# Operands of the split matmuls begin at multiples of 256 bytes, and a head's y replaces silu(z) in place

## The diff under test

x's two split tiles get rows of 1216 floats (4864 bytes) in place of 1168 (4672 bytes); unused tiles ("before_w", "before_x", "after_x") and a smaller filler shift what lies behind them. y_s and the parts of w_o are written into x's rows from column 16 on, where the live tokens begin, and no longer from column 0. The 4.5 KB tile `ot` goes: the product with silu(z) is written over silu(z) for each unit of 128 prompt rows straight from PSUM, and only the samples' o keeps a tile (`ob`). For this the first third of z's sigmoid moves from the end of the head before to the head itself, after the wait for the y store.

```
+X_ROW = 1216
...
         state = c.sb(ctx, "state_turned", [P, KC, 2 * NB])
+        c.sb(ctx, "before_w", [P, 40])
         w = WeightTiles(c, ctx, "w", 2, 4)
...
-            c.sb(conv, "room_for_w3", [P, 1000])
+            c.sb(conv, "room_for_w3", [P, 960])
...
-                sp.dma_start(d["ys"][bass.ds(h, 1)].rearrange("o p n -> (o p) n"), ot[:, :]).then_inc(y_stored, 16)
+                sp.dma_start(d["ys"][bass.ds(h, 1)].rearrange("o p n -> (o p) n"), zs[:, :]).then_inc(y_stored, 16)
...
-                        pool.tensor_tensor(c.xl[:, k, 0:LIVE], y_again[:, (k % 2) * LIVE:(k % 2 + 1) * LIVE],
-                                           c.xh[:, k, 0:LIVE].bitcast(F32), ALU.subtract).then_inc(yl_ok, 1)
+                        pool.tensor_tensor(c.xl[:, k, META:TOK], y_again[:, (k % 2) * LIVE:(k % 2 + 1) * LIVE],
+                                           c.xh[:, k, META:TOK].bitcast(F32), ALU.subtract).then_inc(yl_ok, 1)
...
-            act.activation(ot[:, SEQ:LIVE].rearrange("p (c s j) -> p c s j", s=2, j=DS)[:, :, s, :],
+            act.activation(ob[:, :].rearrange("p (c s j) -> p c s j", s=2, j=DS)[:, :, s, :],
...
-            act.activation(c.xh[:, k, 0:LIVE], src, ACT.Copy).then_inc(yh_ok, 1)
+            act.activation(c.xh[:, k, META:TOK], src, ACT.Copy).then_inc(yh_ok, 1)
...
+            if h:
+                act.wait_ge(y_stored, 16 * h + 16)
+            z_sigmoid(h, 0, z_bank(h, par, 0))
             z_sigmoid(h, 1, z_bank(h, par, 1))
...
                 turned(("x", TILES - 1))
-                act.wait_ge(y_ok, h + 1)
-                z_sigmoid(h + 1, 0, proj_bank(h, par, 1 + TILES))
             else:
                 for n, (a, e) in enumerate(LIVE_CHUNKS):
-                    act.wait_ge(y_ok, HEADS + n)
-                    act.activation(c.xh[:, HEADS - 1, a:e], ot[:, a:e], ACT.Copy).then_inc(yh_ok, 1)
+                    if n == 2:
+                        act.wait_ge(y_ok, HEADS)
+                    else:
+                        act.wait_ge(o_out, PROMPT_UNITS * h + 1 + PROMPT_UNITS - 3 * n)
+                    act.activation(c.xh[:, HEADS - 1, META + a:META + e], zs[:, a:e], ACT.Copy).then_inc(yh_ok, 1)
...
-                dve.wait_ge(y_stored, 16 * h + 16)
+                dve.wait_ge(proj_out, z_bank(h, h % 2, 2)[0] + 1 + 2)
             a = ORDER[u] * P
             dve.wait_ge(pv_ok, NGROUPS * h + groups_before(u + 1) + 2)
-            dve.tensor_copy(ot[:, a:a + P], c.bank_o[:, 0:P]).then_inc(o_out, 1)
+            dve.tensor_tensor(zs[:, a:a + P], c.bank_o[:, 0:P], zs[:, a:a + P], ALU.mult).then_inc(o_out, 1)
...
-            for a, e in [(0, LIVE)] if nxt else LIVE_CHUNKS:
-                dve.tensor_tensor(ot[:, a:e], zs[:, a:e], ot[:, a:e], ALU.mult).then_inc(y_ok, 1)
+            dve.tensor_tensor(zs[:, SEQ:LIVE], ob[:, :], zs[:, SEQ:LIVE], ALU.mult).then_inc(y_ok, 1)
...
-        return c.xh[:, kt, half * HALF:(half + 1) * HALF], c.xl[:, kt, half * HALF:(half + 1) * HALF]
+        a = META + half * HALF
+        return c.xh[:, kt, a:a + HALF], c.xl[:, kt, a:a + HALF]
...
-                    out, y = so_banks[3 * s + n][:, 0:b - a], x_moving(c, a, b)
+                    out, y = so_banks[3 * s + n][:, 0:b - a], x_moving(c, META + a, META + b)
...
-        b.ot = c.sb(ctx, "o_turned", [P, LIVE])
-        b.zs = c.sb(ctx, "silu_z", [P, LIVE])
-        b.vc = [c.sb(ctx, "cache_v_rows", [P, 2, QUADS, P])]
+        b.ob = c.sb(ctx, "o_samples_turned", [P, P])
+        b.zs = c.sb(ctx, "silu_z_then_y", [P, LIVE])
+        b.vc = [c.sb(ctx, name, [P, 2, QUADS, P]) for name in ("cache_v_rows", "cache_v_rows_2")]
...
-            b.vc.append(c.sb(rest, "cache_v_rows_2", [P, 2, QUADS, P]))
...
-        c.xh = c.sb(ctx, "x_hi", [P, KC, TOK], F32R)
-        c.xl = c.sb(ctx, "x_lo", [P, KC, TOK], F32R)
+        c.sb(ctx, "before_x", [P, 64])
+        c.xh = c.sb(ctx, "x_hi", [P, KC, X_ROW], F32R)
+        c.xl = c.sb(ctx, "x_lo", [P, KC, X_ROW], F32R)
         c.xm = c.sb(ctx, "x_meta", [P, KC, META])
+        c.sb(ctx, "after_x", [P, 16])
```

More of the change, by code:

```diff
@@ L822, in attention @@
     at_meta = buf.at_meta
-    qbd, ot, zs, os = buf.qbd, buf.ot, buf.zs, buf.os
+    qbd, ob, zs, os = buf.qbd, buf.ob, buf.zs, buf.os
     w3_flat = w3[:, :, :].rearrange("p k e -> p (k e)")
@@ L1498, in scalar @@
         copy_rows(0, TILES - 1, (TILES - 1, c.bank_t[(TILES - 1) % 2]))
-        z_sigmoid(0, 0, (TILES - 1, c.bank_p[(TILES - 1) % 2]))
         all_heads(act, head)
@@ L1602, in head @@
                     dve.wait_ge(yh_ok, HEADS + n)
-                    dve.tensor_tensor(c.xl[:, HEADS - 1, a:e], ot[:, a:e], c.xh[:, HEADS - 1, a:e].bitcast(F32),
-                                      ALU.subtract).then_inc(y_last_ok, 1)
+                    dve.tensor_tensor(c.xl[:, HEADS - 1, META + a:META + e], zs[:, a:e],
+                                      c.xh[:, HEADS - 1, META + a:META + e].bitcast(F32), ALU.subtract).then_inc(y_last_ok, 1)
         dve.sem_inc(proj_out, 2)
```

## The program it belongs to

```
xn = rmsnorm(x);  B, C, h, z_c, q, k, v, z_s, g_c, g_s = split(xn @ w_in + b_in)
y_c = silu(z_c) * (B * causal_depthwise_conv3(C * h))
q, k = per-head rmsnorm;  z = q.k / sqrt(d)                  # 8 heads of 128
A[t,s] = sigmoid(z[t,s]) * prod_{s<j<t} (1 - sigmoid(z[t,j]))  # strictly s < t
y_s = silu(z_s) * sum_s A[t,s] v_s
m = sigmoid(g_c) * (y_c @ w_conv_o) + sigmoid(g_s) * (y_s @ w_sb_o)
out = x + m @ w_o
```

## Where the time went without the edit

| | |
|---|---|
| time, median of 3 runs | 1674.54 us (1672.89 to 1676.75) |
| the profiled execution's own time | 1674.89 us |
| its span in the profile | 1673.1 us |
| mean granted TensorE clock | 0.997 |
| TensorE busy (PE) | 1641.0 us, 98%, 10565 matmuls |
| weight loads (PEld, beside PE) | 1550.9 us, 93% |
| VectorE busy (DVE) | 584.1 us, 35% |
| ScalarE busy (ACT) | 511.7 us, 31% |
| GpSimd busy (POOL) | 375.8 us, 22% |
| chain that ended last | PE 91%, DMA 4% |

### One profiled run, no edit

The page is one execution under the profiler, slowest core; times in us unless marked ns, Lnnn a source line. Parts: engine busy times, 40 slices in busy tenths (PEclk is TensorE's granted clock), DMA queues, the critical chain, the costliest instruction groups (busy, mean ns, idle before and its releaser), DMA issues.

```text
span 1673.1 us, 26662 instructions
## 1 busy us (share of the span) xinstructions
PE 1641.0 (98%) x10565; PEld 1550.9 (93%) x10565; DVE 584.1 (35%) x960; ACT 511.7 (31%) x1217; POOL 375.8 (22%) x348
## 2 busy tenths in 40 slices
PE   8999999999999999999999999999999999799999
PEld 7999999999999999999989898998989898799977
DVE  5333234333300000035444444535353534555211
ACT  6112222112112111224443443434343534522300
POOL 3212121112122122223131212121221212612400
PEclk9999999999999999999999999999999999999999
DMA  5111111011422222343242424233342236643422
GB/s 168 39 38 50 38 38 50 26 49 38 122 98 81 79 78 81 96 127 91 68 117 71 117 64 135 65 100 100 89 108 76 62 91 219 187 146 123 154 101 101
DMA packets 218457, 154.02 MB, mean 92 GB/s; under 512 B 8695, under 2 KB 204359, under 8 KB 218109
## 3 DMA queue, kind: packets, MB, share of 16 engines
q1 hardware_dynamic: 218364, 152.73, 30.6%
HBM read 120.45 MB, written 32.25 MB: 91 GB/s over the span
## 4 chain that ended last, share of the span: by engine, by line
PE 91%; DMA 4%; SPq 1%; ACT 1%; DVE 1%; issue 1%; POOL 1%; ACTq 0%; DVEq 0%; POOLq 0%
PE bank_p L73 17%; PE bank_p L74 16%; PE bank_p L75 16%; PE bank_o L1240 4%; PE bank_z L1186 4%; PE bank_z L74 3%; PE bank_z L73 3%; PE bank_z L75 3%; PE bank_s L73 3%; PE bank_s L74 3%; PE bank_s L75 3%; PE bank_t L1227 2%; PE bank_o L74 2%; PE bank_o L73 2%; PE bank_o L75 2%; DMA out_k_prompt<-qk_rows 2%
## 5 line engine op out<-in xcount | busy, mean ns | idle before, releaser
L73 PE MATMUL bank_p<-x_hi,w_hi 128*128 128x384 f32 (+1 forms) x768 | 262.5, 342 | 0.7 <-ACT c_part L524 0.7
L75 PE MATMUL bank_p<-x_hi,w_lo 128*128 128x384 f32 (+1 forms) x768 | 260.8, 340 | 0.0
L74 PE MATMUL bank_p<-x_lo,w_hi 128*128 128x384 f32 (+1 forms) x768 | 260.6, 339 | 0.0
L156 POOL TENSOR_TENSOR w_lo<-w_raw,w_hi 128x1024 fp32r<-128x1024 f32 x56 | 139.7, 2494 | 525.5 <-ACT w_hi L151 525.5
L73 PE MATMUL bank_p<-wqkv_hi,x_hi 128*128 128x384 f32 x576 | 200.0, 347 | 0.0
L75 PE MATMUL bank_p<-wqkv_hi,x_lo 128*128 128x384 f32 x576 | 194.0, 337 | 0.0
L74 PE MATMUL bank_p<-wqkv_lo,x_hi 128*128 128x384 f32 x576 | 193.7, 336 | 0.0
L73 PEld LDWEIGHTS bank_p<-x_hi,w_hi 128*128 128x128 f32 x768 | 144.7, 188 | 2.7 <-DVE conv_out L662 1.6
L75 PEld LDWEIGHTS bank_p<-x_hi,w_lo 128*128 128x128 f32 x768 | 144.5, 188 | 0.0
L74 PEld LDWEIGHTS bank_p<-x_lo,w_hi 128*128 128x128 f32 x768 | 144.3, 188 | 0.0
L1544 DVE TENSOR_TENSOR_SCAN one_minus_beta<-one_minus_beta 128x1040 f32<-128x1040 f32 (+8 forms) x72 | 116.8, 1623 | 35.1 <-ACT one_minus_beta L1361 35.0
(11 more groups left out here) (306 smaller groups left out, 3361.5 us busy)
## 6 DMA issues: line engine op xcount, KB each, us to landing
w_raw<-in_w_in SPq DMA_DIRECT2D x48, 512.0 KB, 3.7
cache_k_rows<-in_cache_k SPq DMA_DIRECT2D x64, 256.0 KB, 3.8
cache_v_rows<-in_cache_v SPq DMA_DIRECT2D x64, 256.0 KB, 4.6
wqkv_raw<-in_w_in SPq DMA_DIRECT2D x24, 512.0 KB, 5.3
m_part_scratch<-gates_out SPq DMA_DIRECT2D x8, 576.0 KB, 2.8
gate_scratch<-gates_out SPq DMA_DIRECT2D x8, 576.0 KB, 2.8
gate_s<-gate_scratch SPq DMA_DIRECT2D x8, 576.0 KB, 4.0
m_part<-m_part_scratch SPq DMA_DIRECT2D x8, 576.0 KB, 5.1
```

Of the source, the lines that this page charges most:

```text
L73: pe.matmul(out, lh(k), rh(k), start=k == 0, stop=False)
L74: pe.matmul(out, lh(k), rl(k), start=False, stop=False)
L75: mm = pe.matmul(out, ll(k), rh(k), start=False, stop=k == KC - 1)
L156: pool.tensor_tensor(self.lo[:, s, :, :], self.raw[:, s, :, :], self.hi[:, s, :, :].bitcast(F32), ALU.subtract).then_inc(self.lo_ok, 1)
```

## On the chip

Change in run time: -0.65%.

The changed kernel takes 1662.42 us (median of 6 runs, 1659.85 to 1667.02) against 1674.88 us for the kernel before in the same comparison: ratio 0.9935, interval 0.9921 to 0.9948, about 0.65% faster. The medians lie 12.5 us apart; the interval of the ratio stands for 8.7 to 13.2 us. The forecast was 1623 us with a range of 1575 to 1660 us; the direction was right, the size four times too large.

What follows compares the result with a forecast made beforehand. The prediction took TensorE to bound the kernel, with matmuls over 98% of the span. Its one gain, 51 us from closer matmul spacing, with nothing from vector work or earlier y stores, gave 1623 us, range 1575 to 1660.

Steps and rivals of the forecast that it cites:

- That TensorE's spacing is what moves the end: Whole kernel: matmuls cover 98% of the span, so closer matmul spacing on TensorE can shorten it.
- the granted clock: TensorE throughout the kernel: claimed to run at full clock in every slice.
- 7,344 matmuls at 7 ns each, 51 us: All stages, convolution to output: aligning both operands saves 7 ns a matmul, 51 us; 22 us at 3 ns, 95 at 13.
- The overhead: Convolution stage: 384-column matmuls start 176.4 ns apart against an estimated 160 ns, so about 16 ns is overhead.
- The spread between the worst and the best row (6 ns): Output stage: weight rows take 232, 233 and 228 ns a matmul, so the moving operand's place is worth up to 6 ns.
- A little for the weights: Small unsized addition within the 7 ns a matmul, for weights that lie off 256-byte multiples.
- That the convolution stage showed no pattern, and would still gain: Convolution stage: no row-to-row pattern seen, but weights off 256-byte multiples in every product, so alignment should help.
- The case for slower: Heads: alignment gives nothing; first z sigmoid waits for y store, 2.8 us in seven heads, 20 us, 1694 us; slower 0.06.
- the shorter vector work: Heads: dropping one full-width vector multiply per head gains nothing, since it lies beside a busy TensorE.

## Looking back

### Why the prediction was wrong in size

**The main cause of the 12.5 us.** In every split product but those of 400 columns, the operand that streams and the operand that is loaded as weights now begin at the same place modulo 256 bytes, and the matmuls follow each other more closely: where x streams, 173.3 ns in place of 175 to 177 for 384 columns, and 226.7 in place of 227 to 233 for 512. What the runs show to count is the distance between the two starts. With everything moved up by 128 bytes together, so that both operands began elsewhere but still alike, the kernel kept the gain and took 1663.0 us; with x alone moved by 128 bytes it took 1675.9 us. With x's row pitch put back alone, so that the distance steps by 64 bytes from row to row, it took 1673.4 us.

The forecast had the cost in each operand's own place off a multiple of 256 bytes. That the change gained although this was not the cause was luck: putting both operands on multiples also brings their distance to 0.

**That TensorE's spacing is what moves the end** was right: the busy time of TensorE fell by 10.3 us of the span's 12.7. The other 2.4 us are shorter waits of TensorE, mostly for the q and k rows from VectorE. These waits also shrank in a variant that lost the whole gain, so they are not shown to be the change's work, and VectorE's work does not lie wholly beside a busy TensorE, as the forecast took it to. Nor was the granted clock full throughout, as the forecast also had it: for 10.2 us between the heads and the merge of the kernel before, it was 0.50.

**The failed step is the term "7,344 matmuls at 7 ns each, 51 us".** It measured 1.4 ns each in TensorE's busy time (10.3 us over 7,344), and 1.7 ns if the waits are put on it as well (12.7 us), for three reasons.

- The overhead was taken as mostly removable: 384 columns, one a cycle at 2.4 GHz, are 160 ns, so 16 of the 176 ns were called overhead, up to 13 of them to be had. Of it 13.3 ns stay even in the products with distance 0: 173.3 ns is the time of 416 columns for 384 columns of work, the steps in a steady product are all 173 or 174 ns, and no stream of 384 columns settled clearly lower in any of the seven traces. Each of these matmuls has a weight load of its own beside it. The Trainium skill, "TensorE: Matmul & The Clock Gate", section "Back-to-back issue gap", gives 2.5 ns above the columns for an isolated gap and says that a stream of weight loads and matmuls is set by both; an estimate from its formula is 162.5 ns, and this stream never comes near that.
- The spread between the worst and the best row (6 ns) was taken as the gain of all. The best rows had nothing to gain: the fastest output block of the kernel before, 5.46 us, is within 0.02 us of the 5.44 us that blocks take now, and the four kinds of row averaged 5.54 us, 4 ns a matmul and not 6. In the other stages less was lost still: about 3 ns where x streams in the convolution, 1.8 ns where it streams in the gates, nothing in the products with y_c, which ran at 173.3 ns before the change as well, and almost nothing in the qkv products (mean spacing 174.3 ns before, 174.2 after, waits left out).
- "A little for the weights" was added because the weights were off 256-byte multiples. With x's rows right and the weights left 32 bytes off, the convolution ran at 173.3 ns all the same: there the weights cost nothing for where they begin.

The trace of before also held a bound that the forecast did not use. The products with y_c had both operands off multiples of 256, at places that never change, and already the lower spacing of 173.3 ns. Taken as the best to be had, it bounds the gain near 23 us, an estimate (176.4 less 173.3 ns, times 7,344).

**That the convolution stage showed no pattern, and would still gain**, was right for the wrong reason. The forecast put the loss on the weights; with x's rows right and the weights as they were, it was gone. The distance changes from row to row there too, and steps of 171 to 180 ns stand side by side in one product. Why no pattern by row comes of it is open: gains and losses that run on from one matmul into the next would fit, but that is not shown.

**The case for slower**, that the first z sigmoid would wait for the y store, did not come about. The changed kernel's timeline around one head's end:

```profile
1020.98 0.28 DVE L1601 TENSOR_TENSOR silu_z_then_y<-o_samples_turned,silu_z_then_y 128x128 f32<-128x128 f32 x1
1021.29 0.33 SPq L1026 DMA_DIRECT2D y_s_scratch<-silu_z_then_y  x1
...
1024.06 3.05 ACT L915 ACTIVATE wqkv_hi<-wqkv_raw 128x768 fp32r<-128x768 f32 x4
...
1027.00 0.58 ACT L1421 ACTIVATE silu_z_then_y<-bank_p,bias_turned 128x384 f32<-128x384 f32 x1
```

The store goes out 5.7 us before the sigmoid, and ScalarE is splitting weights until then; it shows no wait. The same holds for the other heads: ScalarE waited ahead of 16 of the 24 z sigmoids, each time for TensorE. With this half of the change alone the kernel took 1675.1 us against 1673.7 us before (medians; the ratio of the comparison is 1.0001, with an interval of 0.9989 to 1.0012), so the shorter vector work was worth nothing that could be measured either, as forecast.

**What stays open.** Why the distance costs is not shown. The Trainium skill, "TensorE: Matmul & The Clock Gate", "Part 2: What happens when you issue a matmul", says that the streaming operand and the weights have a read port each; the runs show that the two streams are not independent in time all the same: with x alone moved by 128 bytes a matmul of 384 columns took 176.0 ns and not 173.3. Nor is the distance all: at a distance of 160 the y_c products took 173.3 ns in the kernel before and 176.7 ns in the variant without the unused tiles, with the same places modulo 256 and the tiles only 3072 bytes higher. So a distance of 0 gave the gain here, but the distance modulo 256 alone does not fix the spacing. A stream may settle into more than one rhythm; that was not tried.

### What to carry to other kernels

Where a TensorE-bound kernel streams and loads a new pair of operands for every matmul, lay out both so that they begin at the same place modulo 256 bytes, for every row (a row pitch that is a multiple of 256), and don't spend room on the multiple itself. Before pricing such a change, look for the tightest steady stream of the same shape in the trace, and price the change by the difference to it: here no variant ran clearly below it. A difference between best and worst rows is a spread, not a gain: average it over the rows.

### What was unexpected of the hardware

Steady start-to-start times of matmuls by the distance (moving start less weight start, modulo 256 bytes), from the traces of the kernel before, after and the five variants:

| distance | 384 columns, ns | 512 columns, us per 24 |
|---|---|---|
| 0 | 173.3 | 5.44 to 5.46 |
| 64 | 173.3 | 5.49 to 5.51 |
| 128 | 175.4 to 176.3 | 5.57 to 5.60 |
| 160 | 173.3 or 176.7 | |
| 192 | 175.4 on average (173.3 to 176.7) | 5.60 to 5.61 |
| 224 | 173.3 | |

So a pair can be off by 64 bytes for nothing at 384 columns and for 2 to 3 ns a matmul at 512. The chunks of 400 columns, which begin 64 bytes ahead of the live tokens, kept a distance of 192 in the changed kernel and 183.3 ns; with x moved by 128 bytes their distance was 64 and they took 180.0 ns, again 13.3 ns above their columns, one a cycle at 2.4 GHz. No variant gave both their best.
